# Projection and middle stage of a hybrid decoder step in one block per engine, with the query latent normalised earlier and the page gathers placed differently

## What was changed

- Both stages stand in one block per engine; the barriers and the clearing between them are gone, and the second stage waits on semaphores of the first (`F[...]`) where it takes over a bank or a tile. One PSUM allocation serves both, with other bank numbers in the second stage.
- The sum of squares, power, broadcast and scaling of the query latent move from the start of the second stage to between the units of tiles 13 and 14 of the first.
- The key unit of the sampled positions goes ahead of the value and latent units of tile 15; the small loads of the second stage are issued behind that unit, in another order (`tables` and `state` first, the query gain much earlier).
- The eight heads: the product of head h + 1 is issued ahead of the rotation and splitting of head h; the first four use other banks. The evictions of the retention output no longer stand ahead of the squares, which are one instruction after the heads.
- The gathers: 8 of rotary keys and 2 pages behind the units from tile 9 on, 20 pages behind six units of the end, the last 10 (6 before) in the second stage, after the store of the prompt's state has landed.

The core of the diff follows; lines that only change their indentation, bank numbers or names, and parts moved word for word, are left out.

```diff
-    units += [(KU, DEC), (CU, DEC), (VU, DEC)]
+    units[units.index((KU, TILES - 1)) + 1:] = [(KU, DEC), (VU, TILES - 1), (CU, TILES - 1), (CU, DEC), (VU, DEC)]
...
-            for x, src in (("q_gain", T["q_norm_gain"]), ("uq_raw", T["w_uq"].rearrange("(c p) n -> p c n", p=P))):
-                sp.dma_start(E[x][:], src).then_inc(E["sem"]["uq"], 16)
             for u in range(2):
                 sp.wait_ge(z_st[u], 16 * (len(gates) // 2))
-            for to, src in (("state", T["state"].rearrange("h d v -> d h v")), ("tables", T["tables"]), ("gr", T["GR"].rearrange("h p t -> p h t"))):
+            for to, src in (("tables", T["tables"]), ("state", T["state"].rearrange("h d v -> d h v"))):
                 sp.dma_start(E[to][:], src).then_inc(E["sem"]["tab"], 16)
+            sp.dma_start(E["uq_raw"][:], T["w_uq"].rearrange("(c p) n -> p c n", p=P)).then_inc(E["sem"]["uq"], 16)
+            sp.dma_start(E["gr"][:], T["GR"].rearrange("h p t -> p h t")).then_inc(E["sem"]["tab2"], 16)
...
-                if pk == KU and pi > 1:
+                if pk == KU and 1 < pi < DEC:
...
+                    store_c(TILES - 1)
...
+        def query_scale(n):
+
+            if units[n] == (VU, OTHER - 1):
+                g.wait_ge(S["proj"], own_units[-1] + 1)
+                g.memset(wide[:], 1.0).then_inc(S["wide"], 1)
+                g.memset(qst[:], 1.0).then_inc(S["wide"], 1)
+            elif units[n] == (CU, OTHER - 1):
+                g.wait_ge(S["qst"], 2)
+                g.tensor_tensor(rq[:], qst[:], bc(half[:], P, OT + 1), ALU.pow).then_inc(S["qrs"], 1)
...
+            if kind == "own" or n < at[KU, EARLY]:
+                return
+            if (kind, e) == (KU, EARLY):
+                g.wait_ge(S["scaled"], PREP.index(DEC) + 1)
+                g.wait_ge(S["idx"], 2)
+            if n < at[CU, OTHER - 1]:
+                j = [m for m in range(at[KU, EARLY], NU) if units[m][0] != "own"].index(n)
+                if j < 8:
+                    gather_ropes(g, T, E, j)
+                elif j < 10:
+                    gather_page(g, T, E, j - 8)
+                return
             if (kind, e) == (CU, OTHER - 1):
                 g.wait_ge(S["proj"], n + 1)
                 g.wait_ge(S["xlo"], 2 * len(PREP))
                 g.wait_ge(S["sq"], len(PREP))
-                g.wait_ge(S["idx"], 2)
-            if (kind, e) == (KU, OTHER):
+            if (kind, e) == (VU, OTHER):
                 g.wait_ge(S["wlo"], NW)
-            if (kind, e) == (VU, DEC):
-                g.wait_ge(S["proj"], at[KU, DEC] + 1)
-            if (kind, e) in ((KU, DEC), (CU, DEC)):
-                for j in range(4):
-                    gather_ropes(g, T, E, 4 * (kind == CU) + j)
-            elif n >= at[CU, OTHER - 1]:
-                k = [m for m in range(at[CU, OTHER - 1], NU) if units[m] not in ((KU, DEC), (CU, DEC))].index(n)
-                for i in range(*((3 * k, 3 * k + 3) if k < 6 else (18, 22) if k == 6 else (22, 26))):
+            many = {(CU, OTHER - 1): 3, (KU, OTHER): 3, (VU, OTHER): 4, (CU, OTHER): 4, (KU, DEC): 3, (VU, OTHER + 1): 3}
+            behind = 2 + sum(many.get(units[m], 0) for m in range(at[CU, OTHER - 1], n))
+            for i in range(behind, behind + many.get((kind, e), 0)):
                     gather_page(g, T, E, i)
...
+            if n and units[n - 1] == (VU, OTHER - 1):
+                a.wait_ge(S["proj"], own_units[-1] + 1)
+                a.wait_ge(S["cqs"], QL // P)
+                a.activation(csq[:], cq[:], ACT.Square).then_inc(S["csq_"], 1)
...
-                if e == DEC:
-                    state_behind()
...
+        def query(n):
+
+            if units[n] == (CU, OTHER - 1):
+                v.wait_ge(S["qsum"], 1)
+                v.wait_ge(S["wide"], 2)
+                x = bk[:, 5, 0:2 * (OT + 1)].rearrange("p (g a) -> p g a", a=2)
+                v.tensor_scalar(qst[:, 0:OT], x[:, 0:OT, 0], QD / QL, QD * EPS, ALU.mult, ALU.add).then_inc(S["qst"], 1)
+                v.tensor_scalar(qst[0:DEC_T, OT:], x[0:DEC_T, OT:, 0], QD / QL, QD * EPS, ALU.mult, ALU.add).then_inc(S["qst"], 1)
+            elif units[n] == (KU, OTHER):
+                v.wait_ge(S["qrs"], 1)
+                one = ident[:].rearrange("p (a n) -> p a n", a=1)
+                v.tensor_tensor(qdg[:], bc(one, P, OT, P), bc(rq[:, 0:OT].rearrange("p (g a) -> p g a", a=1), P, OT, P), ALU.mult).then_inc(S["qdg"], 1)
+                v.tensor_scalar(qdgd[:], ident[0:DEC_T, 0:DEC_T], rq[0:DEC_T, OT:], None, ALU.mult).then_inc(S["qdg"], 1)
+            elif units[n] == (VU, OTHER):
+                v.wait_ge(S["qbc"], 1)
+                v.wait_ge(S["csq_"], 1)
+                for c in range(QL // P):
+                    v.scalar_tensor_tensor(cq[:, c], bk[:, 6, 0:TOK], E["q_gain"][:, c:c + 1], cq[:, c], ALU.mult, ALU.mult).then_inc(S["cqn"], 1)
...
+        def query(n):
+
+            if units[n] == (CU, OTHER - 1):
+                t.wait_ge(S["csq_"], 1)
+                t.wait_ge(S["sq"], len(PREP))
+                t.wait_ge(S["wide"], 1)
+                for g in range(OT + 1):
+                    c = own_cols(OTHER + g)
+                    r = width(OTHER + g)
+                    for k in range(QL // P):
+                        i = t.matmul(bk[0:r, 5, 2 * g:2 * g + 2], csq[:, k, c], wide[:, 0:2], start=k == 0, stop=k == QL // P - 1)
+                i.then_inc(S["qsum"], 1)
+            elif units[n] == (VU, OTHER):
+                t.wait_ge(S["qdg"], 2)
+                t.matmul(bk[:, 6, 0:OWN], wide[:], qdg[:], start=True, stop=True)
+                t.matmul(bk[:, 6, OWN:TOK], wide[0:DEC_T], qdgd[:], start=True, stop=True).then_inc(S["qbc"], 1)
...
-    IN_FRONT = 26
+    IN_FRONT = 22
 
-    HEADS, SCORES, PROBS, VALUES = (6, 7, 2, 3), (2, 3, 6, 7), (5, 0, 1, 5), 4
+    RETAIN, HEADS, SCORES, PROBS, VALUES = (5, 6), (4, 1, 5, 6), (2, 3, 4, 1), (0, 5, 6, 0), 7
 
-    STEPS = [("square", 0), ("ra", 0), ("ra", 1), ("qsum", 0), ("snew", 0), ("da", 0), ("rm", 0), ("qdg", 0), ("qbc", 0), ("rm", 1), ("ro", 0), ("head", 0),
-             ("dm", 0), ("head", 1), ("ro", 1), ("head", 2), ("do", 0), ("head", 3), ("head", 4), ("head", 5), ("head", 6), ("head", 7), ("ql", 0), ("ups", 0),
+    STEPS = [("start", 0), ("ra", 0), ("ra", 1), ("rm", 0), ("rm", 1), ("snew", 0), ("da", 0), ("dm", 0), ("head", 0), ("ro", 0),
+             ("head", 1), ("oe", 0), ("query", 0), ("ro", 1), ("oe", 1), ("do", 0)]
+    for h in range(1, NH):
+        STEPS += [("head", h + 1)] * (h + 1 < NH) + [("query", h)]
+    STEPS += [("ql", 0), ("osq", 0), ("ups", 0),
...
+    def gpsimd(g):
+        g.wait_ge(F["proj"], F["units"])
+        g.wait_ge(F["cn"], TILES + 1)
+        g.wait_ge(F["ct_st"], 64 * TILES)
...
-            if s == "qsum":
-                g.wait_ge(S["qst"], 2)
-                g.tensor_tensor(rq[:], qst[:], half[:, 0:OT + 1], ALU.pow).then_inc(S["qrs"], 1)
+            if s == "start":
                 g.wait_ge(T["stored"]["state_p"], 16)
                 for k in range(IN_FRONT, N_PAGES):
                     gather_page(g, T, E, k)
-            elif s == "head":
+            elif s == "query":
                 g.wait_ge(S["qh"], i + 1)
                 g.tensor_tensor(qa[1][:, i], qf[:, i % 4], qa[0][:, i].bitcast(F32), ALU.subtract).then_inc(S["ql_"], 1)
...
-            elif s == "ro":
+            if s == "oe":
                 a.wait_ge(S["ro"], i + 1)
-                copy(os_[:, 2 * i:2 * i + 2, PROMPT], bk[:, 2 + i].rearrange("p (h t) -> p h t", h=2), "oe")
-                a.wait_ge(S["oe"], i + 1)
                 if i == 0:
-                    a.wait_ge(S["qsum"], 1)
-                a.activation(osq[:, 2 * i:2 * i + 2, PROMPT], os_[:, 2 * i:2 * i + 2, PROMPT], ACT.Square).then_inc(S["osq"], 1)
+                    a.wait_ge(T["stored"]["latents1"], 32)
+                    a.wait_ge(F["ct_st"], 64 * TILES)
+                    a.wait_ge(F["cn"], TILES + 1)
+                copy(os_[:, 2 * i:2 * i + 2, PROMPT], bk[:, 2 + i].rearrange("p (h t) -> p h t", h=2), "oe")
...
+            elif s == "osq":
+                a.wait_ge(S["oe"], 2)
                 a.wait_ge(S["doe"], 1)
-                a.activation(osq[:, :, SAMPLED], os_[:, :, SAMPLED], ACT.Square).then_inc(S["osq"], 1)
+                a.activation(osq[:], os_[:], ACT.Square).then_inc(S["osq"], 1)
...
+            elif s == "query":
+                u = i % 4
+                nope, rot, _ = parts(i)
                 a.wait_ge(S["qadd"], i + 1)
                 a.wait_ge(S["qn"], i + 1)
...
+                if i == 0:
+                    t.wait_ge(F["cqn"], QL // P)
+                    t.wait_ge(F["radd"], RH)
+                    t.wait_ge(F["kth"], OT)
...
-                    t.wait_ge(S["sn1"], 1)
+                    t.wait_ge(F["last"], 1)
                 if i in (2, 3):
-                    t.wait_ge(S["oe"], i - 1)
+                    t.wait_ge(S["am"], i - 1)
                 f = slice(i * P, (i + 1) * P)
```

(201 more changed lines are left out.)

1790 lines of the change are left out of this document (850 added, 940 removed).

## The computation

```python
h = rms_norm(x, norm_g)
z = h @ w_in                                   # 1024 x 4512
q_r, k_r, v_r, g_r, c_q, c_kv, k_pe, g_m, mg_r, mg_m = jnp.split(z, ...)
q_r = rope(q_r, pos); k_r = rope(k_r, pos) * (RET_DK ** -0.5)
ret_o, ret_state = ret_mixer(q_r, k_r, v_r)    # chunkwise retention, 4 heads of 128
ret_o = head_rms(ret_o) * jax.nn.silu(g_r)
c_q = rms_norm(c_q, q_norm_g)                  # the query latent, 384 wide
q = (c_q @ w_uq).reshape(B, S, MLA_HEADS, MLA_NOPE + MLA_ROPE)   # 8 heads of 64 + 32
q_nope, q_pe = q[..., :MLA_NOPE], rope(q[..., MLA_NOPE:], pos)
c_kv = rms_norm(c_kv, kv_norm_g); k_pe = rope(k_pe, pos)
mla_o = mla_mixer(q_nope, q_pe, c_kv, k_pe, w_uk, w_uv) * jax.nn.silu(g_m)
merged = sigmoid(mg_r) * (ret_o @ w_br_ret) + sigmoid(mg_m) * (mla_o @ w_br_mla)
y = x + merged @ w_out

# mla_mixer for the sampled positions: past_lat and past_pe are rows of a paged cache
s_past = einsum('bthc,bkc->bhtk', q_nope @ w_uk, past_lat) + einsum('bthr,bkr->bhtk', q_pe, past_pe)
p = softmax(concat([s_past, s_new]) * scale)
o = (p[..., :P] @ past_lat + p[..., P:] @ c_kv) @ w_uv
```

## The kernel as it stood

| | before |
|---|---|
| median of 3 runs | 703.08 us (701.51 to 734.96) |
| the profiled execution's own time | 698.93 us |
| its span, slowest core (core 3) | 696.9 us (cores 686.6 to 696.9) |
| PE busy | 622.1 us, 89% |
| DVE, ACT, POOL busy | 345.2, 259.2, 136.5 us |
| first stage, first to last PE instruction | up to 329.7 us |
| second stage, first PE instruction | 350.25 us |

### One profiled run, no edit

One profiled execution on the slowest core, in us unless ns is written; L12 is line 12 of the kernel. 1 busy time (PEld: TensorE's weight loads), 2 busy tenths in 40 slices (PEclk: granted clock), 3 DMA queues, 4 the chain that ended last, 5 costly groups with the idle time before them and its releaser, 6 DMA issues. The chain is left out here.

```text
span 696.9 us, 10197 instructions; the slowest of 8 cores (686.6 to 696.9 us)
## 1 busy us (share of the span) xinstructions
PE 622.1 (89%) x3772; PEld 534.0 (77%) x3772; DVE 345.2 (50%) x712; ACT 259.2 (37%) x526; POOL 136.5 (20%) x176
## 2 busy tenths in 40 slices
PE   1989999999999999998088697999999996999995
PEld 1868888998899998884086455887889786999964
DVE  4465445644434332222014343777877785677532
ACT  3532333423243221111013220467765774455411
POOL 0025323221220121566641412000000001000000
PEclk9999999999999999999558798999999998999998
DMA  8783233764423411355822701400000394655000
GB/s 240 217 280 104 101 116 115 233 189 138 124 63 131 127 37 37 100 151 163 281 72 67 270 2 32 123 2 1 1 2 1 106 338 138 240 182 181 1 32 32
DMA packets 46224, 83.08 MB, mean 119 GB/s; under 512 B 7984, under 2 KB 27968, under 8 KB 46048
## 3 DMA queue, kind: packets, MB, share of 16 engines
q1 hardware_dynamic: 43360, 73.53, 33.0%
q0 software_dynamic: 2816, 8.92, 4.3%
HBM read 72.55 MB, written 9.87 MB: 118 GB/s over the span
## 5 line engine op out<-in xcount | busy, mean ns | idle before, releaser
L104 PE MATMUL f_bank<-f_w,f_xt 128*128 128x512 f32 (+1 forms) x336 | 123.0, 366 | 15.6 <-DVE f_w L674 15.6
L105 PE MATMUL f_bank<-f_w,f_xt 128*128 128x512 f32 (+1 forms) x336 | 121.0, 360 | 0.0
L106 PE MATMUL f_bank<-f_w,f_xt 128*128 128x512 f32 (+1 forms) x336 | 120.9, 360 | 0.0
L104 PEld LDWEIGHTS f_bank<-f_w,f_xt 128*128 128x128 f32 x336 | 63.5, 189 | 25.6 <-issue 14.0
L106 PEld LDWEIGHTS f_bank<-f_w,f_xt 128*128 128x128 f32 x336 | 63.4, 189 | 9.1
L105 PEld LDWEIGHTS f_bank<-f_w,f_xt 128*128 128x128 f32 x336 | 63.6, 189 | 8.4
L1532 ACT ACTIVATE t_prob<-t_bank,t_nm 128x512 f32<-128x512 f32 x48 | 32.9, 694 | 25.9 <-DVE t_nm L1588 25.8
L1556 DVE TENSOR_TENSOR t_pt<-t_bank,t_pt 128x512 fp32r<-128x512 f32 x48 | 33.1, 689 | 13.6 <-ACT t_pt L1512 13.1
L475 POOL TENSOR_TENSOR f_kr<-f_kr,m_ks 128x512 f32<-128x512 f32 (+1 forms) x17 | 28.3, 1663 | 42.1 <-DVE m_ks L712 42.1
L609 ACT ACTIVATE f_pt<-f_bank 32x128 fp32r<-32x128 f32 x16 | 4.3, 267 | 81.1 <-PE f_bank L884 61.6
L104 PE MATMUL f_bank<-f_xo,f_wb 128*128 128x264 f32 x120 | 34.2, 285 | 0.0
(11 more groups left out here) (325 smaller groups left out, 1529.1 us busy)
## 6 DMA issues: line engine op xcount, KB each, us to landing
f_raw<-in_w_in SPq DMA_DIRECT2D x23, 512.0 KB, 6.7
e_w<-in_w_in SPq DMA_DIRECT2D x16, 512.0 KB, 4.6
f_x<-in_x_turned SPq DMA_DIRECT2D x14, 512.0 KB, 5.7
f_rows<-in_x_all SPq DMA_DIRECT2D x14, 512.0 KB, 6.2
between_CT<-f_ct SPq DMA_DIRECT2D x32, 128.0 KB
e_ct<-between_CT SPq DMA_DIRECT2D x8, 512.0 KB, 7.5
e_w<-in_w_branch SPq DMA_DIRECT2D x8, 512.0 KB, 4.5
e_wo<-in_w_out SPq DMA_DIRECT2D x1, 4096.0 KB, 18.5
```

The lines of the kernel that those rows point to most:

```text
L104: pe.matmul(out, lh, rh, start=start, stop=False)
L105: pe.matmul(out, lh, rl, start=False, stop=False)
L106: return pe.matmul(out, ll, rh, start=False, stop=stop)
```

## Measured

The edit saved 3.4% of the run time.

The changed kernel ran in 674.99 and 680.11 us, beside 700.01 to 703.08 us of the kernel before: 24 us less, a ratio of 0.9658 with a 95% interval of 0.9558 to 0.9758. So single rows are read on core 3, which was the slowest of the kernel before (696.9 us) and now spans 663.7 us, and sizes are also given as means over all eight cores.

A forecast was written before the change was run, and what follows sets the result against it. PE was taken to be held at the stage seam by the barrier, waiting for POOL's gathers and draining transfers; 26 + 4 - 1 = 29 us off 703 gives 674 us, range 662 to 690.

The forecast's parts named there:

- the normalisation adds about 1 us to the first stage: First stage, which takes over the query latent's normalisation: lengthens it by about 1 us, subtracted from the gain.
- The first head, 26 us earlier: Seam of the stages: without the barrier PE goes on at about 331, first head at 338 instead of 364.
- Among the heads, 4 us: Eight heads, 28.5 us: products one head ahead save only 4 us, as POOL first issues ten gathers (about 12 us).
- The strongest way to the other side: Seam: transfers end no earlier than 347, POOL's gathers precede the heads; saving 9 to 10 us, 693 us; within 2%: 0.12.

## Looking back

### Why the prediction was nearly right, with one term far off

The prediction was 674 us, by removing 26 us in front of the first head and 4 us among the heads, and adding 1 us to the first stage. The kernel took 675.0 and 680.1 us, 24 us less than before in place of 29.

- **The main cause: POOL's gathers no longer stand between the stages.** Before, all engines met at a barrier while POOL was issuing indirect gathers, 1.2 us apart, until 344.6 us of the span on core 3, and PE idled 17.6 to 20.5 us on the eight cores. The change takes away both the barrier and most of the issuing behind the last matmul. With the barrier put back alone PE idled 1.1 to 3.8 us and the kernel took 683.6 us; with the gathers put back alone it took 685.4 and 687.9 us; with both put back PE idled 10.6 to 13.7 us, until some 5 us behind POOL's last gather on every core, and the kernel took 692.2 us. That is 14.6 us of the 24 by times (692.2 less 677.6, the mean of 675.0 and 680.1), and some 13 by the ratios to the kernel before timed beside each (0.984 against 0.966, the latter known to 0.010). So the barrier in itself was never the 20 us; it passed POOL's backlog on to every engine. The prediction named POOL and the barrier rightly. The rest of the gain is in the second stage: from the retention products to the first head it takes 3.3 us in the mean where it took 13.2. With barrier and gathers put back it took 5.2 us at the lower clock, so most of that is the normalisation gone from there and some 2 us the clock. The order of the heads is worth 6.4 us; the longer first stage takes 9.4 us of all this back.
- **The term that failed: "the normalisation adds about 1 us to the first stage".** The first stage's end came 9.4 us later in the mean of the cores (4.9 on core 3). Of this, 2.9 us (0.5 on core 3) are there when tile 13's latent is scaled, and 2.8 already one tile earlier, ahead of the normalisation's products and of the late gathers. The kernels with an edit put back or with a part left out have 1.2 to 2.8 us there, and no run shows the cause. The other 6.5 us are three things. PE's own products for the normalisation take 2.4 us on core 3 (1.62 and 0.84), not 1. Behind 230 us of the span PE waits 3.1 us in the mean, where it waited 0.4. And the granted clock falls below 1.00 behind these waits on six cores (to 0.91 between 300 and 310 us on core 3), by an estimate from the clock and the length of the stretch 1.6 us. The wait comes from POOL's list: the query's power stands there ahead of the gathers and waits 8.16 us for the sum, the gathers start 9 us later, and the scale of tile 14's latent, ready to be computed at 300.2 us, is computed behind them at 306.08. From tile 13's scale to the stage's end it takes 53.6 us, where it took 47.1 before; without the normalisation it took 49.4, without the 20 late gathers 49.2. Either removal gives more than 4 of the 6.5 us, as fits a loss that needs both. The Trainium skill says in "PSUM — Partial Sum Buffer", section "Engine vs sequencer instructions", that the queues of ScalarE, VectorE and GpSimd are strictly first in, first out. The trace agrees: the 0.60 us power waited about 6 us behind gathers that had nothing to do with it.
- **The first head, 26 us earlier: right on core 3 (26.1) by luck, too much in the mean (19.3).** The prediction let PE go on at 331 us and put the first head 7 us later, for the latent stores that it would wait for. On core 3 PE went on at 334.6 us, as the first stage was longer, and the head came 3.3 us later without waiting for a store. The two errors cancel at 338. In the mean the longer first stage weighs more. Core 3 was the slowest core before and the only one read.
- **Among the heads, 4 us: near in the mean (27.7 to 24.3 us), and not on any group of cores.** On cores 0 to 3 the heads took 27.4 us and take 21.7, on cores 4 to 7 they took 28.0 and take 26.9. With the heads in turn they took 30.7 us in the mean, so the order is worth 6.4 us, and 3 us were lost elsewhere. POOL's ten gathers of the second stage, 12.2 us of its time, keep the first four heads' buffers until 350.75 us on core 3, and PE's retention products stand between the first heads; which of them costs the 3 us was not run. On cores 4 to 7 ACT also stands still for 7.4 to 11.4 us in all behind the first or second head, and on cores 5 and 7, the two with the longest spans, the heads take 28.8 and 28.3 us:

```profile
358.26 0.39 ACT L1107 ACTIVATE d_qf<-bank 64x264 f32<-64x264 f32 x1 [11.40 <-remote]
```

That is core 5; the profile has no releaser for it on the core, and in the kernel before there is no such wait. Its cause is open, and it bears on the time, which goes by the slowest core.

- **The strongest way to the other side, transfers that are waited for all the same, did not come to pass** on core 3 of the changed kernel, where PE was busy through the whole seam. With the gathers put back at their old places the first head came at 345 to 353 us on four of eight cores, as that way had it, but no row shows that a transfer was what they waited for.
- **What is open.** The barrier may wait for POOL's issuing or for what it issued to land: on core 3 the last data moved at 346 to 347 us before and at 340 to 341 with both put back, some 2 us behind the last gather's issue and 3 us before PE went on, and no run parts the two. From the sampled latent queries to the end the mean took 304.8 us before and 306.8 after, and 306.8 to 308.1 in every other run, 2 us that no row here explains. What the unit order (sampled keys ahead of tile 15's values) is worth was not run alone.

### What to carry to other kernels

A barrier costs what the last engine to reach it still has on its list: before removing one, look for the engine that is late and for what it is doing, because moving that work can bring most of the same gain. Work that is moved onto an engine which is idle most of the time is costed by its place in that engine's list, not by its duration: ask which wait it carries, and what short work of others comes behind it. And read the marks on all cores: the core that was slowest before can gain more than the others, and another can be the slowest after.

### What the runs showed of the hardware that was not expected

- An indirect gather keeps POOL for 0.95 us (the first of a series up to 1.4 us) and the next one starts 1.2 us after it, whatever the DMA engines carry (a share of 0.91 between 319 and 326 us of the changed kernel, 0.64 between 338.6 and 350.7): the issuing, not the transfer, set how long POOL was away.
- A barrier of all engines stopped PE for 1.1 to 3.8 us where POOL had issued its last gather 7 us or more before the last first-stage matmul.
- POOL stood 4.9 to 5.2 us at the barrier behind its last gather when both edits were back, and 5.6 to 6.6 us in the kernel before, which has a second barrier and clears semaphores; with the gathers long issued PE passed in less.
